# Up products of rounded rows and remainders in one instruction, with the weight remainders moved behind the activations'

## The edit

The two activations' buffers become one tile, so that the rounded rows and their remainders stand side by side. In all steps but the last, one matmul of 512 columns multiplies a rounded weight by both; the product by the remainder goes to the second half of the same PSUM bank and is no longer added up by TensorE. ScalarE copies the second halves of two banks to the arena, ahead of the rounding of weights; VectorE adds them to the first halves, scales the sum in the arena, and the taps read it there. Each half step has two banks, which serve all steps instead of every second one. The weight remainder that followed the second half's scaling is now made after the remainder of the hidden tile.

```diff
-        XT1, XT2 = (split_buffer(f"XT{i + 1}", 4 + i, [P, KD, S]) for i in range(2))
+        XT_BOTH = split_buffer("XT_both", 4, [P, 2, KD, S])
+        XT1, XT2 = XT_BOTH[:, 0], XT_BOTH[:, 1]
...
# ScalarE, step j, half g
                         act.wait_ge(up_mm, past(up_mm) + 2 * j + g + 1)
+                        if j < FF_STEPS - 1:
+                            if j:
+                                act.wait_ge(up_scaled, past(up_scaled) + 4 * (j - 1) + 2 * g + 1)
+                            nc.scalar.activation(up_second[:, g], psum[:, 4 + 2 * g:6 + 2 * g, S:2 * S], ACT.Copy).then_inc(tap2, 1)
 
                         if FF_OF[j, g] + W_BUFS < USES_1:
                             split_round(act, past, FF_OF[j, g] + W_BUFS)
...
                             last = nc.scalar.activation(
-                                y[:, j % 2, g, m, :], psum[:, 4 + 2 * (j % 2) + g, m * S:(m + 1) * S], ACT.Identity,
+                                y[:, j % 2, g, m, :], up_whole[:, g, m], ACT.Identity,
...
# VectorE
                     for g in range(2):
                         dve.wait_ge(up_mm, past(up_mm) + 2 * j + g + 1)
-                        both = psum[:, 4 + 2 * (j % 2) + g, :].rearrange("p (m s) -> p m s", m=2)
-                        nc.vector.tensor_tensor(both, both, roots.unsqueeze(1).broadcast_to([P, 2, S]), ALU.mult).then_inc(up_scaled, 1)
-                        if FF_OF[j, g] + W_BUFS < USES_1:
+                        first = psum[:, 4 + 2 * g:6 + 2 * g, 0:S]
+                        both_roots = roots.unsqueeze(1).broadcast_to([P, 2, S])
+                        if j < FF_STEPS - 1:
+                            dve.wait_ge(tap2, past(tap2) + 4 * j + 2 * g + 1)
+                            nc.vector.tensor_tensor(up_whole[:, g], first, up_second[:, g], ALU.add).then_inc(up_scaled, 1)
+                            dve.wait_ge(up_scaled, past(up_scaled) + 4 * j + 2 * g + 1)
+                            nc.vector.tensor_tensor(up_whole[:, g], up_whole[:, g], both_roots, ALU.mult).then_inc(up_scaled, 1)
+                        else:
+                            nc.vector.tensor_tensor(up_whole[:, g], first, both_roots, ALU.mult).then_inc(up_scaled, 1)
+                        if g == 0 and FF_OF[j, g] + W_BUFS < USES_1:
                             split_rest(dve, past, FF_OF[j, g] + W_BUFS)
...
                                 last = nc.vector.scalar_tensor_tensor(
-                                    out=dst, in0=psum[:, 4 + 2 * (j % 2) + g, m * S:m * S + S - tap],
+                                    out=dst, in0=up_whole[:, g, m, 0:S - tap],
...
-                    if j >= 1 and FF_OF[j - 1, 2] + W_BUFS < USES_1:
-                        split_rest(dve, past, FF_OF[j - 1, 2] + W_BUFS)
-
                     for n, m in enumerate(hidden_parts(j)):
                         dve.wait_ge(h_round, past(h_round) + j + n + 1)
                         nc.vector.tensor_tensor(hT2[:, j % 2, m], hT[:, j % 2, m], hT1[:, j % 2, m].bitcast(F32),
                                                 ALU.subtract).then_inc(h_ready, 1)
+                    if FF_OF[j, 1] + W_BUFS < USES_1:
+                        split_rest(dve, past, FF_OF[j, 1] + W_BUFS)
+                    if j >= 1 and FF_OF[j - 1, 2] + W_BUFS < USES_1:
+                        split_rest(dve, past, FF_OF[j - 1, 2] + W_BUFS)
...
# TensorE
                 def up(j):
-                    if j >= 2:
-                        pe.wait_ge(conv, past(conv) + 2 * (j - 1))
...
                     for g in range(2):
+                        if j:
+                            pe.wait_ge(up_scaled, past(up_scaled) + 4 * (j - 1) + 2 * g + 1)
...
                         for m in range(2):
-                            dst, c = psum[:, 4 + 2 * (j % 2) + g, m * S:(m + 1) * S], slice(m * P, (m + 1) * P)
+                            bank, c = 4 + 2 * g + m, slice(m * P, (m + 1) * P)
                             for k in range(KD):
...
-                                nc.tensor.matmul(dst, w1[:, k, c], XT1[:, k, :], start=(k == 0), stop=False)
-                                nc.tensor.matmul(dst, w1[:, k, c], XT2[:, k, :], start=False, stop=False)
-                                last = nc.tensor.matmul(dst, w2[:, k, c], XT1[:, k, :], start=False, stop=(k == KD - 1))
+                                if j < FF_STEPS - 1:
+                                    nc.tensor.matmul(psum[:, bank, :], w1[:, k, c], XT_BOTH[:, :, k, :], start=(k == 0), stop=False)
+                                else:
+                                    nc.tensor.matmul(psum[:, bank, 0:S], w1[:, k, c], XT1[:, k, :], start=(k == 0), stop=False)
+                                    nc.tensor.matmul(psum[:, bank, 0:S], w1[:, k, c], XT2[:, k, :], start=False, stop=False)
+                                last = nc.tensor.matmul(psum[:, bank, 0:S], w2[:, k, c], XT1[:, k, :], start=False, stop=(k == KD - 1))
```

More of the change, by code:

```diff
@@ L278 @@
     "root_rows_then_table": (2, 3, 0),
-    "up_products_scaled": (22, 0, 0), "turned_in_psum": (13, 13, 0), "turned_first_parts_by_dve": (4, 0, 0), "turned_first_parts_by_act": (12, 1, 0),
+    "up_products_summed_then_scaled": (42, 0, 0), "turned_in_psum": (13, 13, 0), "turned_first_parts_by_dve": (4, 0, 0), "turned_first_parts_by_act": (12, 1, 0),
     "turned_second_parts": (19, 5, 0), "weights_first_parts": (49, 24, 0), "weights_second_parts": (49, 24, 0),
@@ L291 @@
     "diff_normalised": (1, 0, 0), "output_projected": (4, 4, 0), "residual_after_mixer": (4, 4, 0),
-    "up_projected": (22, 0, 0), "last_tap": (22, 0, 0), "middle_tap": (11, 0, 0), "convolved": (22, 0, 0),
+    "up_projected": (22, 0, 0), "second_rows_copied_and_last_tap": (42, 0, 0), "middle_tap": (11, 0, 0), "convolved": (22, 0, 0),
     "gates_silu": (11, 0, 0), "hidden_ready": (12, 0, 0), "down_projected": (14, 0, 0),
@@ L427, in build @@
         dsqs = mqr.rearrange("p h s -> p (h s)").rearrange("p (u n) -> p u n", n=DIFF_V)
+        up_second = place(2 * 2 * S).rearrange("p (g m s) -> p g m s", g=2, m=2)
+        up_whole = place(2 * 2 * S).rearrange("p (g m s) -> p g m s", g=2, m=2)
         end_att = cursor[0]
@@ L599, in build @@
         root_table = sem("root_rows_then_table")
-        up_scaled = sem("up_products_scaled")
-        tap2 = sem("last_tap")
+        up_scaled = sem("up_products_summed_then_scaled")
+        tap2 = sem("second_rows_copied_and_last_tap")
         tap1 = sem("middle_tap")
@@ L1307, in _ @@
                             act.wait_ge(h_whole, past(h_whole) + j - 1)
-                        act.wait_ge(up_scaled, past(up_scaled) + 2 * j + g + 1)
+                        act.wait_ge(up_scaled, past(up_scaled) + (4 * j + 2 * g + 2 if j < FF_STEPS - 1 else 4 * j + g + 1))
                         for m in range(2):
@@ L1790, in _ @@
                 dve.wait_ge(turned, past(turned) + 4 * 3 + 1)
-                nc.vector.tensor_copy(roots, psum[:, 6, 0:S]).then_inc(root_table, 1)
+                nc.vector.tensor_copy(roots, psum[:, 3, 0:S]).then_inc(root_table, 1)
                 dve.wait_ge(root_table, past(root_table) + 2)
@@ L1798, in _ @@
                         dve.wait_ge(up_mm, past(up_mm) + 2 * j + g + 1)
-                        both = psum[:, 4 + 2 * (j % 2) + g, :].rearrange("p (m s) -> p m s", m=2)
-                        nc.vector.tensor_tensor(both, both, roots.unsqueeze(1).broadcast_to([P, 2, S]), ALU.mult).then_inc(up_scaled, 1)
-                        if FF_OF[j, g] + W_BUFS < USES_1:
+                        first = psum[:, 4 + 2 * g:6 + 2 * g, 0:S]
[8 more added lines that the diff above has]
+                        if g == 0 and FF_OF[j, g] + W_BUFS < USES_1:
                             split_rest(dve, past, FF_OF[j, g] + W_BUFS)
-                    dve.wait_ge(tap2, past(tap2) + 2 * (j + 1))
+                    dve.wait_ge(tap2, past(tap2) + (4 * (j + 1) if j < FF_STEPS - 1 else 4 * j + 2))
                     for tap, col, done in ((1, C_W1, tap1), (2, C_W0, conv)):
@@ L2511, in up @@
                 def up(j):
-                    if j >= 2:
-                        pe.wait_ge(conv, past(conv) + 2 * (j - 1))
-                    if j == 1:
-                        pe.wait_ge(root_table, past(root_table) + 2)
                     for g in range(2):
+                        if j:
+                            pe.wait_ge(up_scaled, past(up_scaled) + 4 * (j - 1) + 2 * g + 1)
                         if j == 0 and g == 1:
@@ L2519, in up @@
                             for t in range(TT):
-                                last = nc.tensor.transpose(psum[:, 6, t * P:(t + 1) * P], token_roots[:, t, :], ident)
+                                last = nc.tensor.transpose(psum[:, 3, t * P:(t + 1) * P], token_roots[:, t, :], ident)
                             last.then_inc(turned, 1)
@@ L2527, in up @@
                                     pe.wait_ge(xt_rest, past(xt_rest) + KD + 3 + k + 1)
```

(7 more changed lines are left out.)

## The program it belongs to

```python
for i in range(DEPTH):            # 2 layers
    ...                           # attention heads, x = x + o @ w_o[i]
    up = causal_dwconv(rmsnorm(x, ln2_g[i]) @ w_up[i], conv_w[i], conv_b[i])   # 3 taps along the rows
    g, u = up[..., :D_FF], up[..., D_FF:]                                      # D_FF = 2816
    x = x + (jax.nn.silu(g) * u) @ w_down[i]
return rmsnorm(x, final_g)
```

## Where the time went without the edit

| | |
|---|---|
| median of 3 runs | 1905.75 us (1905.66 to 1906.11) |
| the profiled execution's own time | 1904.64 us |
| its span | 1902.8 us |
| PE busy | 1500.0 us (79%) |
| DVE busy | 792.8 us (42%) |
| ACT busy | 576.7 us (30%) |

### Its profile

How to read it: one execution, slowest core, us unless ns; L and a number is a source line. 1 busy time by engine, 2 the same in 40 slices (tenths; PEclk the granted TensorE clock), 3 DMA queues, 4 the chain that set the end, 5 groups by cost and what they waited for, 6 DMA issues and landing times.

```text
span 1902.8 us, 26346 instructions
## 1 busy us (share of the span) xinstructions
PE 1500.0 (79%) x11284; PEld 1126.4 (59%) x11284; DVE 792.8 (42%) x1245; ACT 576.7 (30%) x906; POOL 62.8 (3%) x56
## 2 busy tenths in 40 slices
PE   8999999999999999996645546379999654545546
PEld 8999999899999899982201212039997211111212
DVE  4557777656777798750100101019964010000101
ACT  4455545445645476330000000017532000000001
POOL 1010000101000000100000000002010000000000
PEclk9999999999999999998867878689999886777778
DMA  9317556431755294589999999998459999999997
GB/s 304 124 30 245 197 178 191 126 111 49 263 177 194 89 283 155 191 352 429 427 427 428 427 427 427 428 397 262 136 197 391 427 427 427 427 428 426 427 428 309
DMA packets 174186, 560.85 MB, mean 295 GB/s; under 512 B 12208, under 2 KB 134502, under 8 KB 146294
## 3 DMA queue, kind: packets, MB, share of 16 engines
q1 hardware_dynamic: 165558, 551.49, 74.6%
q10 hardware_dynamic: 8512, 7.68, 1.3%
HBM read 558.09 MB, written 1.05 MB: 294 GB/s over the span
## 4 chain that ended last, share of the span: by engine, by line
PE 54%; issue 23%; DMA 17%; DVE 4%; ACT 1%; SPq 1%; POOL 0%; POOLq 0%; PEldq 0%; ACTq 0%; DVEq 0%
PE psum L2581 8%; PE psum L2551 5%; PE psum L2834 5%; PE psum L2528 4%; PE psum L2530 4%; PE psum L2529 4%; DMA ring<-in_w_down 3%; DMA ring<-in_w_gate 3%; DMA ring<-in_w_up 3%; DMA arena<-in_w_up 2%; PE psum L2697 2%; DMA arena<-in_w_gate 2%; DMA arena<-in_w_down 2%; PE psum L2446 2%; PE psum L2648 2%
## 5 line engine op out<-in xcount | busy, mean ns | idle before, releaser
L2834 PE MATMUL psum<-ring,arena 128*32 128x512 f32 (+1 forms) x1600 | 281.9, 695 | 195.7 <-DMA ring<-in_w_down 77.2
L2834 PE MATMUL psum<-arena 128*32 128x512 f32 x1024 | 208.6, 708 | 150.8 <-DMA arena<-in_w_down 40.1
L2834 PEld LDWEIGHTS psum<-ring,arena 128*32 128x32 f32 x1600 | 70.9, 128 | 345.9 <-issue 343.3
L915 DVE TENSOR_TENSOR W<-ring,W 128x2048 fp32r<-128x2048 f32 (+1 forms) x96 | 213.9, 2228 | 123.3 <-ACT W L910 122.9
L910 ACT ACTIVATE W<-ring 128x2048 fp32r<-128x2048 f32 (+1 forms) x96 | 178.5, 1860 | 83.8 <-PE psum L2530 40.1
L2528 PE MATMUL psum<-XT,W 128*128 128x256 f32 x704 | 200.1, 284 | 0.2
L2171 DVE TENSOR_TENSOR arena<-arena,psum 128x512 f32<-128x512 f32 x16 | 11.0, 688 | 453.8 <-PE psum L2834 453.8
L2834 PEld LDWEIGHTS psum<-arena 128*32 128x32 f32 x1024 | 50.3, 127 | 252.9 <-issue 252.9
L2530 PE MATMUL psum<-XT,W 128*128 128x256 f32 x704 | 199.1, 283 | 0.0
L2529 PE MATMUL psum<-XT,W 128*128 128x256 f32 x704 | 199.1, 283 | 0.0
L2581 PE MATMUL psum<-rounded_slot,rounded_slot 128*128 128x256 f32 x1216 | 177.1, 285 | 0.6 <-DVE rounded_slot L815 0.6
(11 more groups left out here) (332 smaller groups left out, 2630.0 us busy)
## 6 DMA issues: line engine op xcount, KB each, us to landing
ring<-in_w_down SPq DMA_DIRECT2D x36, 2048.0 KB, 29.6
ring<-in_w_up SPq DMA_DIRECT2D x32, 2048.0 KB, 30.8
ring<-in_w_up SPq DMA_DIRECT2D x58, 1024.0 KB, 5.2
ring<-in_w_in SPq DMA_DIRECT2D x56, 1024.0 KB, 6.9
ring<-in_w_gate SPq DMA_DIRECT2D x28, 2048.0 KB, 34.1
arena<-in_w_up SPq DMA_DIRECT2D x24, 2048.0 KB, 33.3
arena<-in_w_down SPq DMA_DIRECT2D x20, 2048.0 KB, 30.2
arena<-in_w_gate SPq DMA_DIRECT2D x20, 2048.0 KB, 29.7
```

The costliest lines, as they stand in the source:

```text
L915: nc.vector.tensor_tensor(W2[split_pair(v)][:, c], slot(v % SLOTS_1)[:, c], W1[split_pair(v)][:, c].bitcast(F32), ALU.subtract).then_inc(r ...
L2834: last = nc.tensor.matmul(psum[CAP * e:CAP * (e + 1), b, 0:cols.stop - cols.start], src[:, 4 * half + k, CAP * e:CAP * (e + 1)], tiles[e][ ...
```

## Forecast, written ahead of the run

TensorE was taken to limit the feed-forward steps: 0.32 us saved a step, 6.4 us over 20 steps, about 5 us kept after small waits, from 1905.75 us before to 1901.0 us, between 1897.5 and 1908.5 us.

## Timing with the edit

About level: a run takes 0.48% more time than it did.

| | before | after |
|---|---|---|
| median of 5 runs | 1905.75 us | 1915.32 us (1914.42 to 1916.29) |
| the profiled execution's own time | 1904.64 us | 1916.13 us |
| its span | 1902.8 us | 1914.3 us |
| PE, DVE, ACT busy | 1500.0, 792.8, 576.7 us | 1499.2, 821.3, 599.3 us |

The ratio is 1.0048 (95% interval 1.0037 to 1.0059): slower by 0.5%, some 9.6 us.

The account below looks back on a forecast made before the run.

Parts of the forecast that it names:

- The gain of the wide products: Feed-forward up products: one 512-column product for each of 32 pairs of 256 saves 0.32 us a step, 6.4 us over 20 steps.
- The chain: Feed-forward step, from the last up product through copy, rounding, taps and hidden tile to the weight remainder: 11.2 us.
- taps read from the arena: Taps in the chain: reading from the arena rather than PSUM expected a few hundredths cheaper each, so the chain should just fit.
- TensorE's deadline: TensorE wants the second half's weight remainder after down products and half the up products: 5.52 + 5.6 = 11.1 us.
- the tie: Chain of 11.2 us against TensorE's 11.1 us: should just fit, small waits in some steps, about 5 of 6.4 us kept.
- strongest way to the other side: Hand-overs between engines lengthen the chain to 11.7 us, steps to 17.3 us: 5 us more, 1911 us; chance of slower 0.20.

## Looking back

### Why the prediction was wrong

It forecast 1901.0 us and a gain; the kernel became 9.6 us slower.

**The main cause** is the place of the second half's weight remainder together with the work put ahead of it. The remainder that the next up products need was moved to the end of a chain (copy, rounding, taps, hidden tile, its rounding and remainder), which the copy and the add lengthen. In each layer TensorE waits 2.3 to 2.4 us for it in step 2, its clock then falls to half, and that step takes 20.9 us instead of 17.0; in the later steps small waits eat more than the shorter products give. With the weight remainders put back where they were, and all else as in the changed kernel, it took 1904.05 us, 0.9988 of the kernel before, where the change had 1.0048. With the remainders moved in the kernel before and nothing else changed, the ratio was 1.0005; with the new order and the wide products but no copy and no add, 0.9985. Neither part alone makes the loss.

**The gain of the wide products held.** The prediction had one 512-column product in place of two of 256 save 0.32 us a step. With the order put back, eight steps were 0.31 us shorter in the mean in the first layer (16.61 and 16.79 us in turn, against 17.01) and 0.22 us in the second. Over all 20 steps that is 5.7 us of the 6.4 that were counted.

**The chain was sized right, but the hand-overs at its two ends were put at nothing.** The prediction counted 11.2 us for the chain against 11.1 us until TensorE wants the remainder, called it a tie, and let it fit because taps read from the arena would be cheaper. They are not: the eight taps took 3.37 us from the arena and 3.33 us from PSUM, ScalarE's two 1.08 us instead of 1.00. The Trainium skill, page "VectorE: DVE Perf Modes", section "The TRN2 errata", gives VectorE a smaller fixed cost from SBUF than from PSUM, and ScalarE a larger one; the trace agrees for ScalarE and not for these taps, whose other operand lay in SBUF before as well. In a steady step the chain itself took what was counted, from the copy's start at 246.31 us to some 257.4 us, and TensorE's deadline was right too: the down products start at 246.11 us, and without a wait the second half would have followed at 257.17, 11.06 us later. But the copy starts 0.2 us behind the down products, and TensorE resumes at 257.58 us, 0.1 to 0.2 us behind the remainder. Together that is 11.47 us against 11.06, so the tie fell the other way: the steps came to 17.08 to 17.29 us, a loss of 0.15 us a step in the mean where a gain of 0.32 had been counted for all but the last. Over sixteen steps of two layers the loss is 2.35 us.

**What failed is that one steady step was taken for all twenty.** Between the up products of steps 0 and 1 there are no down products, so step 1's up products are done at 173.9 us, when VectorE has only just finished a weight remainder of step 0 (171.53 to 173.81 us) and turns to step 1's first half. It reaches the second half's add of step 1 at 177.26 us, 3.4 us behind, and the chain goes on from there. Then the second half of step 2 wants its weights at 185.2 us and gets them at 187.6. Before, the same remainder was made at 175.70 us, ahead of the taps, and VectorE's lag fell on the hidden tile, whose remainder was made from 186.68 us for down products at 190.42. With the order put back in step 1 alone, step 2 went back to 16.9 and 16.7 us and the kernel to 1911.16 us; the lag then met step 3 with a wait of 1.5 to 1.7 us.

**A price the prediction had not at all is the clock.** After the wait of 2.41 us, 2.40 us were granted at 0.50 and the next 2.50 at 0.82 in the mean; the second half of step 2's up products took 194.76 - 187.63 = 7.13 us where the later steps of this layer have 5.6 to 5.7, so some 1.5 of the 3.84 us lost there are the clock's. In the second layer it is 7.25 us, behind a wait of 2.32 us, and the clock's part is some 1.6 us. The Trainium skill, page "TensorE: Matmul & The Clock Gate", section "HAM oscillation", describes this kind of loss, a wait followed by products at half clock; the trace agrees here with its 0.50. It does not do so behind every wait of this length: with the order put back, TensorE waited 2.47 us at the second layer's end and went on at 1.00.

**The prediction's strongest way to the other side** was hand-overs that lengthen every step's chain to 11.7 us, 1911 us in all. It had the right chain and nearly the right steady step (17.3 us, measured 17.08 to 17.29), but four fifths of the loss sit in one step of each layer (3.84 + 3.95 of 9.7 us), so its total of 1911 us is short too.

What stays open: how the kernel would do with the added work put elsewhere. With the order put back, the gain is 2.6 us only, since 3.7 us are given back at the ends of the two layers: TensorE is sooner done with the up products, VectorE begins to scale the last of them 0.98 and 1.38 us after TensorE has gone on (0.20 in the first layer of the kernel before), and so TensorE waits 2.1 and 2.5 us for the last hidden tile where it was 1.2. In the first layer the clock then falls to 0.50, and the next twelve products take 4.45 us instead of 2.88; in the second they take 2.86 us. No run tried to shorten that end, and why the clock fell behind 2.08 us and not behind 2.47 is open.

### What to carry to other kernels

When an in-order engine makes several things for TensorE, order them by when TensorE wants each, and check the first steps by themselves: where the pipeline fills, two bursts of products follow each other and the helpers fall behind, so a chain that ties in the steady state is late there. Count a chain from the end of the work that releases it to the start of the work that it releases: the hand-overs at both ends came to 0.3 to 0.4 us here, as much as the whole gain of a step. And reckon with the clock behind a wait of TensorE: in step 2 it added some 1.5 us to a wait of 2.3 to 2.4 us, while behind a wait of 2.5 us in another kernel it added none.

### What the runs showed of the hardware

Joining two products of 256 columns into one of 512 saves little: products of 512 and 256 columns with their weight loads went at 0.347 to 0.353 us a pair, three of 256 at 0.360, down products of 512 at 0.230, all at a granted clock of 1.00. Reading one operand of 255 columns from SBUF instead of PSUM gave VectorE nothing (3.37 against 3.33 us for eight). And the clock's answer does not follow from a wait's length alone in these traces: it fell to 0.50 behind 2.41 and 2.32 us in the changed kernel and behind 2.08 us in the one with the order put back; it stayed at 1.00 behind 2.47 us in that same kernel, and behind 1.67, 1.54 and 0.95 us in the others.
